# Sums of squares for two norms: seven of eight chunks added by GpSimd, TensorE sums that and the last chunk

## The chip, the cores and the metric

One Trainium2 chip, all 8 cores. Each core computes 128 of the 1024 tokens and holds a window of earlier ones for itself; the cores don't talk to each other. The metric is device microseconds of the slowest core, lower is better.

## The reference, cut to what matters

Two layers. Layer 0 mixes tokens with attention, layer 1 with a causal convolution of 31 taps over gated channels. Both end in the same way, and each RMS norm needs the sum of squares over the 1024 channels of a token:

```
h = rmsnorm(x, pre_norm_g[i])
y = branch(h)                              # attention or convolution
x = x + rmsnorm(y, post_norm_g[i])
x = x + (p[i] @ ple_w_proj[i]) * sigmoid(x @ ple_w_gate[i])
```

The convolution branch is `a, b, z = split(h @ w_in)`, `u = conv(a * sigmoid(b))`, `silu(layernorm(u)) * silu(z) @ w_out`. All is float32. The change concerns two of the sums of squares: the one of the pre-norm of layer 1 (x as layer 0 leaves it, called x2 in the kernel), and the one of the post-norm of layer 1 (y, the output of the convolution branch).

## The kernel before, in words

Channels lie on partitions, in KC = 8 chunks of 128; tokens lie along the free dimension. Layer 0's end and the convolution's input work on NQ = 160 tokens (128 own ones and 32 ahead of them, which the convolution reaches back to), everything behind the convolution on OWN = 128. The function `tail` holds all that follows the attention's output products. It is written as one program for each engine, in an order written out by hand, and the engines wait for each other by semaphores. An engine runs its own instructions strictly in that order.

A sum over channels is a sum over partitions, so TensorE makes it: it multiplies a matrix of ones by the squares of one chunk and accumulates eight such products in a PSUM bank. ScalarE makes the squares, and takes the square root from the bank (`rstd`); VectorE takes the reciprocal.

The order of the work, with the names that matter:

- Gates of layer 0. TensorE multiplies eight chunks of the gate (`multiply_two` for chunks 0 and 1, `multiply` for the others, 16 matmul instructions a chunk). ScalarE takes the sigmoid (`gate_sigmoid`, L1530), VectorE multiplies and adds it to x (`gated`, L1677 and L1682): this is x2. `square_x2` on ScalarE then squares the chunk (L1535) and makes x2 times gain (L1536). TensorE adds the squares of chunk c - 2 behind gate chunk c (`add_x2_squares`, L1427), chunk 6 behind them all, and chunk 7 inside the next products. ScalarE loads a table for the square root between the squares of chunks 6 and 7.
- Convolution's input. For each chunk a pair of products, b and a. The first pair uses x2 times gain before the root is known, and VectorE scales the result; `squares_at` = 4 puts the addition of the last chunk's squares behind the first five of its eight steps. The second pair needs the scaled input y (L1699), and with it the root.
- Convolution. The taps are shared: ScalarE multiplies 10 or 13 (L1547), GpSimd adds those up (L1642), VectorE does the others (L1742 to L1747). TensorE makes the later b, a and z products meanwhile.
- Output of layer 1. Eight chunks of output products ("out", 1, c). VectorE copies chunks 0 to 5 to SBUF (L1651) and ScalarE squares them (L1510); ScalarE squares chunks 6 and 7 from PSUM (L1514) and copies them (L1515), with the table load for the square root between the two. TensorE adds the squares of chunk c - 2 behind output chunk c (`add_squares`, L1423), chunk 6 behind them all, then makes one embedding product (L1416, read by ScalarE at L1524), and adds chunk 7. ScalarE's root is L1520 (`post_std`). VectorE and GpSimd do the post-norm (`post_norm`), and the gates of layer 1 follow.

The weights come in a stream of 512 KB blocks into 8 buffers; a load waits until the products that used its buffer eight blocks earlier are done (L179). GpSimd's program in `tail` is the post-norm of layer 0 for two chunks (L1627, L1629), the tap adds, and the post-norm of layer 1 for two chunks.

Of the kernel before, what the change touches and what calls it, by code (L numbers as in the profile page):

```python
# [23 lines left out]
ALU = mybir.AluOpType  # L24
# [5 lines left out]
KC = DM // P  # L30
# [89 lines left out]
def wait(eng, sem, value):  # L120

    if value > 0:
        eng.wait_ge(sem, value)
# [1113 lines left out]
def tail(nc, a, keep):  # L1237
# [4 lines left out]
    N = (NQ, OWN)  # L1242
    FIRST = USED[W_OUT[0]] - 1
    with ExitStack() as ctx:
# [39 lines left out]
        s_mul = [m.sem(f"gate_times_pp{l}") for l in range(2)]  # L1284
        s_x2 = [m.sem(f"x2_done{l}") for l in range(2)]
        s_psq = m.sem("x2_squared")
        s_pssq = m.sem("x2_squares_added")
        s_pstd = m.sem("pre_std")
        s_prstd = m.sem("pre_rstd")
# [76 lines left out]
        with nc.Block() as block:  # L1366
# [13 lines left out]
            @block.tensor  # L1380
            def _(pe):
                def start(*job):
                    i = place[job]
                    if i >= NRING:
                        pe.wait_ge(*read(*jobs[i - NRING]))
                    return ring[i % NRING]

                def multiply(blk, job, n, moving):

                    w.wait_raw(pe, blk)  # L1390
                    out = start(*job)
                    for k in range(KC):
                        last = pe.matmul(out[:, 0:n], w.whole(blk, k), moving[:, k, :], start=k == 0, stop=k == KC - 1)  # L1393
                    last.then_inc(w.s_mm, 1)

                def multiply_two(blks, two, n, moving, ready, squares_at=None):

                    for blk in blks:
                        w.wait_raw(pe, blk)
                    outs = [start(*job) for job in two]  # L1400
                    for k in range(KC):
                        pe.wait_ge(*ready(k))
                        for blk, out in zip(blks, outs):
                            last = pe.matmul(out[:, 0:n], w.whole(blk, k), moving[:, k, :], start=k == 0, stop=k == KC - 1)  # L1404
                            if k == KC - 1:
                                last.then_inc(w.s_mm, 1)
                        if k == squares_at:
                            add_x2_squares(KC - 1)

                def embedding(l, c):  # L1410
                    out = start("pp", l, c)
                    if c == 0:
                        pe.wait_ge(*((keep.s_pw0, 32), (s_pw1, 32))[l])
                    for k in range(2):
                        weights = keep.pw0[k] if l == 0 else pw1[:, k, :]
                        last = pe.matmul(out[:, 0:N[l]], weights[:, c * P:(c + 1) * P], p_in[l][:, k, :], start=k == 0, stop=k == 1)  # L1416
                    last.then_inc(s_ppmm[l], 1)

                def add_squares(l, n):

                    c = SQUARES_ORDER[l][n]
                    pe.wait_ge(s_sq[l], n + 1)
                    pe.matmul(bank_post[:, 0:N[l]], keep.ones[:], squares[:, c, 0:N[l]], start=n == 0, stop=n == KC - 1).then_inc(s_ssq[l], 1)  # L1423

                def add_x2_squares(c):
                    pe.wait_ge(s_psq, c + 1)
                    pe.matmul(bank_pre[:, 0:NQ], keep.ones[:], squares[:, c, :], start=c == 0, stop=c == KC - 1).then_inc(s_pssq, 1)  # L1427

                def add_mean(c):
                    pe.wait_ge(s_cv, c + 1)  # L1430
                    pe.matmul(bank_mean[:, 0:OWN], keep.ones[:], cv[:, c, :], start=c == 0, stop=c == KC - 1).then_inc(s_mean, 1)

                def add_variance(half):
                    pe.wait_ge(s_csq, half + 1)
                    for c in range(KC)[halves[half]]:
                        last = pe.matmul(bank_var[:, 0:OWN], keep.ones[:], cvsq[:, c, :], start=c == 0, stop=c == KC - 1)  # L1436
                    last.then_inc(s_var, 1)

                def conv_z(c):
                    multiply(W_Z + c, ("z", 1, c), OWN, y[:, :, HALO:NQ])  # L1440

                for c in range(KC // 2):
                    embedding(0, c)
                for n in range(KC):
                    add_squares(0, n)
                for c in range(KC // 2, KC):
                    embedding(0, c)
                for c in range(PP1_EARLY):
                    embedding(1, c)
                multiply_two([W_GATE[0] + c for c in range(2)], [("gate", 0, c) for c in range(2)], NQ, x, lambda k: x1_done(0, k))  # L1450
                for c in range(2, KC):
                    multiply(W_GATE[0] + c, ("gate", 0, c), NQ, x)
                    add_x2_squares(c - 2)
                add_x2_squares(KC - 2)
                for c in range(KC):
                    blks, two = [W_AB + 2 * c + i for i in range(2)], [(kind, 1, c) for kind in ("b", "a")]
                    if c == 0:

                        multiply_two(blks, two, NQ, xg, lambda k: (s_xg, k + 1), 4)
                    elif c == 1:  # L1460
                        multiply_two(blks, two, NQ, y, lambda k: (s_h, k + 1))
                    else:
                        for blk, job in zip(blks, two):
                            multiply(blk, job, NQ, y)
                    if c >= 3:
                        add_mean(c - 3)

                for c in range(4):
                    conv_z(c)
                add_mean(KC - 3)  # L1470
                conv_z(4)
                add_mean(KC - 2)
                conv_z(5)
                add_mean(KC - 1)
                conv_z(6)
                for half in range(2):
                    add_variance(half)
                conv_z(7)
                multiply_two([W_OUT[1] + c for c in range(2)], [("out", 1, c) for c in range(2)], OWN, cv, lambda k: (s_g, k + 1))
                for c in range(2, KC):  # L1480
                    multiply(W_OUT[1] + c, ("out", 1, c), OWN, cv)
                    add_squares(1, c - 2)
                add_squares(1, KC - 2)
                embedding(1, PP1_EARLY)
                add_squares(1, KC - 1)
                for c in range(PP1_EARLY + 1, KC):
                    embedding(1, c)
                own = x[:, :, 0:OWN]
                multiply_two([W_GATE[1] + c for c in range(2)], [("gate", 1, c) for c in range(2)], OWN, own, lambda k: x1_done(1, k))
                for c in range(2, KC):  # L1490
                    multiply(W_GATE[1] + c, ("gate", 1, c), OWN, own)

            @block.scalar
            def _(act):
# [8 lines left out]
                def y_square(l, c):  # L1503

                    n = N[l]
                    if l == 1:
                        act.wait_ge(s_pssq, KC)
                    if c < DVE_NORM:
                        act.wait_ge(s_y[l], c + 1)
                        act.activation(squares[:, c, 0:n], y[:, c, 0:n], ACT.Square).then_inc(s_sq[l], 1)  # L1510
                    else:
                        source = y_source(l, c)
                        act.wait_ge(*product("out", l, KC - 1 if l == 0 else c))
                        act.activation(squares[:, c, 0:n], source, ACT.Square).then_inc(s_sq[l], 1)  # L1514
                        act.activation(y[:, c, 0:n], source, ACT.Copy, scale=chan[:, (POST0, POST1)[l], c:c + 1]).then_inc(s_yact[l], 1)  # L1515

                def post_std(l):
                    n = N[l]
                    act.wait_ge(s_ssq[l], KC)
                    act.activation(rstd[:, 0:n], bank_post[:, 0:n], ACT.Sqrt, scale=1.0 / DM, bias=keep.consts[:, 3:4]).then_inc(s_std[l], 1)  # L1520

                def pp_read(l, c):
# [48 lines left out]
                        square_x2(c - 1)  # L1571
                load_table(ACT.Sqrt)
                square_x2(KC - 1)
                act.wait_ge(s_pssq, KC)
                act.activation(rstd[:], bank_pre[:, 0:NQ], ACT.Sqrt, scale=1.0 / DM, bias=keep.consts[:, 3:4]).then_inc(s_pstd, 1)
                load_table(ACT.Sigmoid)
                for c in range(KC + 1):
# [40 lines left out]
            def _(pool):  # L1618
# [11 lines left out]

                pool.memset(warm[:], 1.0).then_inc(s_warm0, 1)  # L1631
                post_norm(0)
                for c in range(KC):

                    sums = acc[c % 2]
# [6 lines left out]
                        pool.tensor_tensor(sums[n % 2][:], sums[n % 2][:], tap[g % len(tap)][:], ALU.add).then_inc(s_padd, 1)  # L1642
                    pool.wait_ge(s_padd, chunk_added(c) - 1)
                    pool.tensor_tensor(sums[0][:], sums[0][:], sums[1][:], ALU.add).then_inc(s_padd, 1)
                post_norm(1)

            @block.vector
# [283 lines left out]
```

## Time and profile before

| | us |
|---|---|
| median of 2 runs | 615.1 |
| the runs | 613.65 and 616.54 |
| the profiled execution, its own time | 613.81 |
| its span, slowest core (core 1) | 612.0 |
| spans of the eight cores | 607.9 to 612.0 |
| convolution, from its first VectorE tap to the last join, core 1 | 519.7 to 565.4 |

The span runs from the first to the last instruction of a core; the execution's own time has some 1.8 us around it. All times in the rows below are microseconds from the start of the span of the core named, core 1 if none is. A fp32 product is shown as two matmul instructions. In the chain of waits each piece begins where the one before it ended; in the timelines an instruction has its own start and duration, and successive ones on an engine overlap a little.

### The profile page before, as it was taken

Reading aid. Unit: us, or ns where it says so; the run is one execution under the profiler, and the core shown is the slowest. Engines: PE = TensorE matmul, PEld = TensorE weight load, DVE = VectorE, ACT = ScalarE, POOL = GpSimd, SP = SyncE. Lnnn points to the kernel's source line nnn. Section 1 sums busy time; section 2 is a strip of 40 time slices with the busy share of each in tenths; the row PEclk is TensorE's granted clock in tenths of the full one; section 3 lists DMA queues with packets and bytes.
Section 4 is the critical chain, followed back from the end, with each engine's and each line's share of the span. In section 5 each row is a group of like instructions: output and inputs, shape, how many; then the busy total and the mean of one; then the engine's idle time right before and its main releaser. Section 6 shows DMA issues by size and latency. Waiting matters only on the chain. (4 is left out here: it accounts for less than half of the span.)

```text
span 612.0 us, 12573 instructions; the slowest of 8 cores (607.9 to 612.0 us)
## 1 busy us (share of the span) xinstructions
PE 593.6 (97%) x4786; PEld 554.6 (91%) x4786; DVE 380.2 (62%) x955; ACT 267.6 (44%) x689; POOL 199.2 (33%) x219
## 2 busy tenths in 40 slices
PE   8999999999999999999999999998999899998988
PEld 6599899899899999999999989998889898987887
DVE  3768693694595496397387477453553334999432
ACT  5753244243335326316306315247550444888531
POOL 4428334325326316315325335000000100897010
PEclk9999999999999999999999999999999999999989
DMA  8966018008008107206305405355678946866561
GB/s 247 304 165 174 26 42 227 9 7 240 31 2 228 48 0 194 84 0 174 105 0 140 137 1 138 104 157 153 193 209 265 304 151 182 257 216 203 174 211 35
DMA packets 24876, 84.75 MB, mean 138 GB/s; under 512 B 3056, under 2 KB 4848, under 8 KB 24688
## 3 DMA queue, kind: packets, MB, share of 16 engines
q1 hardware_dynamic: 24816, 83.94, 46.9%
q8 instruction: 39, 0.64, 0.4%
q14 instruction: 21, 0.17, 0.1%
HBM read 83.41 MB, written 0.52 MB: 137 GB/s over the span
## 5 line engine op out<-in xcount | busy, mean ns | idle before, releaser
L148 PE MATMUL all_bank_p<-layer_h_hi,all_w_hi 128*128 128x336 f32 (+2 forms) x488 | 167.4, 343 | 1.1 <-DVE layer_h_lo L1127 1.1
L150 PE MATMUL all_bank_p<-layer_h_hi,all_w_lo 128*128 128x336 f32 (+2 forms) x488 | 161.2, 330 | 0.0
L149 PE MATMUL all_bank_p<-layer_h_lo,all_w_hi 128*128 128x336 f32 (+2 forms) x488 | 161.1, 330 | 0.0
L196 POOL TENSOR_TENSOR all_w_lo<-all_w_raw,all_w_hi 128x1024 fp32r<-128x1024 f32 x38 | 90.5, 2382 | 129.5 <-ACT all_w_hi L190 129.5
L148 PEld LDWEIGHTS all_bank_p<-layer_h_hi,all_w_hi 128*128 128x128 f32 x488 | 91.6, 188 | 10.4 <-issue 4.5
L150 PEld LDWEIGHTS all_bank_p<-layer_h_hi,all_w_lo 128*128 128x128 f32 x488 | 91.6, 188 | 5.7
L149 PEld LDWEIGHTS all_bank_p<-layer_h_lo,all_w_hi 128*128 128x128 f32 x488 | 91.7, 188 | 4.8
L830 ACT ACTIVATE at_x_or_values_and_prob<-at_x_or_values_and_prob,at_bias 128x520 f32<-128x520 f32 x32 | 23.4, 730 | 132.8 <-DVE at_bias L1083 132.8
L1018 DVE TENSOR_TENSOR at_rope_parts_or_mixed<-all_bank_p,all_sin 64x160 f32<-64x160 f32 (+3 forms) x120 | 70.1, 585 | 1.6
L959 POOL TENSOR_TENSOR at_keys<-at_rope_parts_or_mixed 128x512 f32<-128x512 f32 (+1 forms) x32 | 34.7, 1095 | 72.7 <-DVE at_rope_parts_or_mixed L1018 72.7
L1015 DVE TENSOR_TENSOR at_rope_parts_or_mixed<-all_bank_p,all_cos 128x512 f32<-128x512 f32 (+2 forms) x38 | 28.0, 736 | 44.3 <-PE all_bank_p L150 38.6
L520 PE MATMUL all_bank_p<-all_h_queries,all_w_raw 128*128 128x160 f32 x352 | 50.5, 300 | 0.0
L520 PEld LDWEIGHTS all_bank_p<-all_h_queries,all_w_raw 128*128 128x128 f32 x352 | 48.3, 190 | 0.0
L1642 POOL TENSOR_TENSOR ta_acc<-ta_acc,ta_tap 128x128 f32<-128x128 f32 x85 | 35.5, 453 | 35.7 <-ACT ta_tap L1547 35.6
L842 ACT ACTIVATE at_x_or_values_and_prob<-all_bank_t,at_rstd_of_keys 128x80 f32<-128x80 f32 (+1 forms) x128 | 30.9, 323 | 36.0 <-PE all_bank_t L570 35.8
L190 ACT ACTIVATE all_w_hi<-all_w_raw 128x1024 fp32r<-128x1024 f32 x40 | 42.1, 1053 | 3.4 <-DMA all_w_raw<-w 2.9
L1747 DVE SCALAR_TENSOR_TENSOR all_bank_o<-ta_u,all_chan,all_bank_o 128x128 f32<-128x128 f32 x131 | 35.8, 349 | 0.0
L850 ACT ACTIVATE at_deep_prob<-all_bank_t,at_rstd_of_keys 64x20 f32<-64x20 f32 x128 | 34.9, 272 | 1.2
L1631 POOL MEMSET ta_warm<- 128x1 f32 x1 | 0.1, 98 | 96.9 <-POOLq L448 96.9
L1547 ACT ACTIVATE ta_tap<-ta_u,all_chan 128x128 f32<-128x128 f32 x85 | 30.0, 395 | 0.6 <-POOL ta_acc L1642 0.3
L1090 DVE TENSOR_SCALAR at_x_or_values_and_prob<-at_x_or_values_and_prob,at_den 128x456 f32<-128x456 f32 x32 | 27.7, 866 | 1.1
L825 ACT ACTIVATE at_v_turned_in<-at_v_turned_in 128x64 f32<-128x64 f32 x16 | 4.1, 257 | 54.5 <-PE all_bank_p L150 30.4
(270 smaller groups left out, 1079.2 us busy)
## 6 DMA issues: line engine op xcount, KB each, us to landing
all_w_raw<-w SPq DMA_DIRECT2D x136, 512.0 KB, 5.5
all_w_raw<-xt SPq DMA_DIRECT2D x8, 512.0 KB, 4.3
at_x_or_values_and_prob<-xk SPq DMA_DIRECT2D x5, 512.0 KB, 8.8
ta_pp_weights<-pw SPq DMA_DIRECT2D x1, 1024.0 KB, 6.1
all_h_queries<-xq SPq DMA_DIRECT2D x1, 640.0 KB, 11.2
all_cos<-xk SPq DMA_DIRECT2D x1, 512.0 KB, 13.1
all_sin<-xk SPq DMA_DIRECT2D x1, 512.0 KB, 13.8
at_deep_prob<-xk SPq DMA_DIRECT2D x1, 512.0 KB, 15.4
```

The costliest lines, as they stand in the source:

```text
L148: pe.matmul(out, lhs[0], rhs[0], start=first, stop=False)
L149: pe.matmul(out, lhs[0], rhs[1], start=False, stop=False)
L150: return pe.matmul(out, lhs[1], rhs[0], start=False, stop=last)
L190: act.activation(self.hi[n % NW][:], self.raw[SPLIT[n] % NRAW][:], ACT.Copy).then_inc(self.s_hi, 1)
L196: eng.tensor_tensor(self.lo[n % NW][:], self.raw[SPLIT[n] % NRAW][:], f(self.hi[n % NW][:]), ALU.subtract).then_inc(self.s_lo, 1)
L520: last = pe.matmul(out[:, 0:NQ], w.whole(i, k), keep.hq[:, k, :], start=k == 0, stop=k == KC - 1)
L842: act.activation(probT[0:rows, s % 2, i * NROW:(i + 1) * NROW], bank_t[0:rows, at + i * NROW:at + (i + 1) * NROW], ACT.Copy, scale=rcol[0: ...
L850: last = act.activation(to, source, ACT.Copy, scale=rcol[rows, r:r + 1])
L959: pool.tensor_tensor(keys[g][:, to], cos_part, sin_part, ALU.add).then_inc(s_rot, 1)
L1018: last = dve.tensor_tensor(by_sub_residue(sin_part[there, 0:n], c), by_age(src[here, 0:n], c), sin[here], ALU.mult)
L1642: pool.tensor_tensor(sums[n % 2][:], sums[n % 2][:], tap[g % len(tap)][:], ALU.add).then_inc(s_padd, 1)
L1747: dve.scalar_tensor_tensor(dst, src, wk, dst, ALU.mult, ALU.add).then_inc(s_dtap, 1)
```

## The change

Squares of chunks 1 to 6 are added by GpSimd to those of chunk 0, in place, one after the other, as ScalarE finishes them. TensorE then sums over channels twice only: the buffer of chunk 0, which holds the sum of seven chunks, and chunk 7. For x2 both stand behind the fifth step of the first pair of convolution inputs, where chunk 7 stood alone. For the output of layer 1 the first stands behind the last output chunk, the second behind the embedding product as before.

```
@@ tensor
                         if k == squares_at:
+                            add_x2_squares(0)
                             add_x2_squares(KC - 1)
...
-                    pe.matmul(bank_post[:, 0:N[l]], keep.ones[:], squares[:, c, 0:N[l]], start=n == 0, stop=n == KC - 1).then_inc(s_ssq[l], 1)
+                    pe.matmul(bank_post[:, 0:N[l]], keep.ones[:], squares[:, c, 0:N[l]], start=l == n == 0, stop=n == KC - 1).then_inc(s_ssq[l], 1)
+
+                def add_most_squares():
+
+
+                    pe.wait_ge(s_yadd, KC - 2)
+                    pe.matmul(bank_post[:, 0:OWN], keep.ones[:], squares[:, 0, 0:OWN], start=True, stop=False).then_inc(s_ssq[1], 1)
 
                 def add_x2_squares(c):
-                    pe.wait_ge(s_psq, c + 1)
+                    if c == 0:
+                        pe.wait_ge(s_xadd, KC - 2)
+                    else:
+                        pe.wait_ge(s_psq, c + 1)
...
                 for c in range(2, KC):
                     multiply(W_GATE[0] + c, ("gate", 0, c), NQ, x)
-                    add_x2_squares(c - 2)
-                add_x2_squares(KC - 2)
...
                 for c in range(2, KC):
                     multiply(W_OUT[1] + c, ("out", 1, c), OWN, cv)
-                    add_squares(1, c - 2)
-                add_squares(1, KC - 2)
+                add_most_squares()
                 embedding(1, PP1_EARLY)
                 add_squares(1, KC - 1)
@@ scalar
-                        act.wait_ge(s_pssq, KC)
+                        act.wait_ge(s_pssq, 2)
...
-                    act.wait_ge(s_ssq[l], KC)
+                    act.wait_ge(s_ssq[l], (KC, 2)[l])
...
-                act.wait_ge(s_pssq, KC)
+                act.wait_ge(s_pssq, 2)
@@ gpsimd
                 post_norm(0)
+                for c in range(1, KC - 1):
+                    pool.wait_ge(s_psq, c + 1)
+                    wait(pool, s_xadd, c - 1)
+                    pool.tensor_tensor(squares[:, 0, :], squares[:, 0, :], squares[:, c, :], ALU.add).then_inc(s_xadd, 1)
...
+                for c in range(1, KC - 1):
+                    pool.wait_ge(s_sq[1], c + 1)
+                    wait(pool, s_yadd, c - 1)
+                    pool.tensor_tensor(squares[:, 0, 0:OWN], squares[:, 0, 0:OWN], squares[:, c, 0:OWN], ALU.add).then_inc(s_yadd, 1)
                 post_norm(1)
```

## Rows read from the trace of the kernel before

**Rows 1.** The page, busy time and share of the span by engine.

```profile
PE 593.6 (97%) x4786; PEld 554.6 (91%) x4786; DVE 380.2 (62%) x955; ACT 267.6 (44%) x689; POOL 199.2 (33%) x219
```

**Rows 2.** Chain of waits, end of the gates of layer 0: start, us, what.

```profile
498.20 0.27 PE all_bank_p L1427 x2
...
508.25 2.19 PE all_bank_t L1393 x16
...
511.04 0.54 PE all_bank_p L1427 x2
511.58 2.72 PE all_bank_s L1404 x20
...
514.61 0.41 ACT ta_rstd L1575
...
521.38 0.30 ACT ta_conv_sigmoid L1584
```

**Rows 3.** Chain of waits inside the convolution.

```profile
539.58 2.17 DVE all_bank_o L1747 x9
```

**Rows 4.** Chain of waits, output products of layer 1.

```profile
576.54 1.79 PE all_bank_t L1393 x16
578.33 0.22 PE all_bank_o L1423 x2
...
588.38 0.45 PE all_bank_o L1423 x4
588.82 0.46 PE all_bank_s L1416 x4
```

**Rows 5.** Timeline of ScalarE, end of the outputs; idle time before and its releaser in brackets.

```profile
586.46 0.28 ACT L1514 ACTIVATE ta_squares<-all_bank_t 128x128 f32<-128x128 f32 x1 [1.38 <-PE all_bank_t L1393]
...
588.47 0.28 ACT L1514 ACTIVATE ta_squares<-all_bank_t 128x128 f32<-128x128 f32 x1
588.65 0.36 ACT L1515 ACTIVATE ta_y<-all_bank_t,all_chan 128x128 f32<-128x128 f32 x1
589.31 0.28 ACT L1524 ACTIVATE ta_pp<-all_bank_s 128x128 f32<-128x128 f32 x1 [0.30 <-PE all_bank_s L1416]
589.53 0.37 ACT L1520 ACTIVATE ta_rstd<-all_bank_o,all_consts 128x128 f32<-128x128 f32 x1
```

**Rows 6.** Timeline of TensorE, first pair of the last gates: core 1, then core 5.

```profile
592.71 5.67 PE L1404 MATMUL all_bank_s<-all_h_queries,all_w_raw 128*128 128x128 f32 x32 [1.87 <-DVE all_h_queries L1670]
...
594.01 4.09 PE L1404 MATMUL all_bank_s<-all_h_queries,all_w_raw 128*128 128x128 f32 x32 [1.87 <-DVE all_h_queries L1670]
```

**Rows 7.** Timeline of ScalarE, squares of x2, chunks 6 and 7.

```profile
510.66 0.33 ACT L1535 ACTIVATE ta_squares<-ta_x 128x160 f32<-128x160 f32 x1
...
512.73 0.32 ACT L1535 ACTIVATE ta_squares<-ta_x 128x160 f32<-128x160 f32 x1
```

**Rows 8.** Timeline of GpSimd, two-input operations of the two post-norms.

```profile
487.99 0.60 POOL L1627 TENSOR_TENSOR ta_y<-ta_y,ta_rstd 128x160 f32<-128x160 f32 x1
...
590.97 0.45 POOL L1627 TENSOR_TENSOR ta_y<-ta_y,ta_rstd 128x128 f32<-128x128 f32 x1 [26.39 <-DVE ta_rstd L1657]
```

**Rows 9.** Timeline of VectorE, post-norm of layer 0, with GpSimd busy and without.

```profile
486.87 1.35 DVE L1665 SCALAR_TENSOR_TENSOR ta_y<-ta_y,all_chan,ta_rstd 128x160 f32<-128x160 f32 x2
...
490.06 0.37 DVE L1665 SCALAR_TENSOR_TENSOR ta_y<-ta_y,all_chan,ta_rstd 128x160 f32<-128x160 f32 x1
```

**Rows 10.** Timeline of VectorE, last gate chunk of layer 0.

```profile
510.80 0.32 DVE L1677 TENSOR_TENSOR ta_sigmoid<-ta_sigmoid,ta_pp 128x160 f32<-128x160 f32 x1 [1.63 <-ACT ta_sigmoid L1530]
511.16 0.45 DVE L1682 TENSOR_TENSOR ta_x<-all_h_queries,ta_sigmoid 128x160 f32<-128x160 f32 x1
```

**Rows 11.** Windows: span, busy time by engine, granted clock, DMA share, GB/s.

```profile
594.00:595.00 1.00, 1.00 (x6) 1.00 (x6) 0.89 (x5) 0.00 (x0) 0.00 (x0) 0.50 0.00 0
577.00:589.00 12.00, 12.00 (x110) 12.00 (x110) 1.16 (x4) 4.02 (x12) 0.00 (x0) 1.00 0.87 273
```

**Rows 12.** The page, weight loads: count, size, median us to landing.

```profile
all_w_raw<-w SPq DMA_DIRECT2D x136, 512.0 KB, 5.5
```

More of the change, by code:

```diff
@@ L1286, in tail @@
         s_psq = m.sem("x2_squared")
+        s_xadd = m.sem("x2_squares_added_by_pool")
+        s_yadd = m.sem("y_squares_added_by_pool1")
         s_pssq = m.sem("x2_squares_added")
```

## The prediction

> **What bounds the kernel now.** I read the page first. TensorE is busy nearly all of the span [rows 1], but the change touches a handful of its matmuls in the last fifth, so the average says little. What matters is, in each of the two places, which wait ends last. For that I read the chain of waits, then the timelines of ScalarE, VectorE and GpSimd beside it.
>
> First place, the gates of stage one. The chain runs through TensorE alone: a gate chunk takes 2.17 to 2.19 us, and behind each from the third on comes one addition of squares, 0.27 us [rows 2]. Behind the last gate chunk (it ends at 508.25 + 2.19 = 510.44) the chain leaves TensorE: the addition of chunk 6 can't start before 511.04, when ScalarE has squared that chunk. The first 20 matmuls of the convolution's input (2.72) and the addition of chunk 7 follow, and at 514.61 ScalarE takes the root [rows 2]. The reader should see that the additions and the wait lie in series with the root, the VectorE work and the second pair of products, at whose end ScalarE starts the first taps at 521.38 [rows 2]. From there the taps rule: the chain stands on VectorE's runs of nine [rows 3]. A convolution that starts earlier ends earlier by as much, unless something else is late.
>
> Second place, the output products of stage two. The chain is TensorE again: a chunk takes 1.79, an addition 0.22, then an embedding product 0.46 ahead of the last addition [rows 4]. ScalarE's root follows at 589.53 [rows 5], VectorE's post-norm after it, then the last gates at 592.71 [rows 6].
>
> **The change, part by part.**
> (1) x2 squares on TensorE. Before, eight additions; after, two, both inside the first pair of convolution inputs. Five of those that go (chunks 0 to 4) lay ahead of the end of gate chunk 7: 5 x 0.27 = 1.35. From that end to the start of the pair's products, 511.58 - 510.44 = 1.14 go altogether: the addition of chunk 5, the wait for ScalarE's square of chunk 6, and the addition of chunk 6 with its slower start of 0.54 [rows 2]. One addition, of the summed chunk, is new behind the 20 matmuls: 0.27. Sum: 1.35 + 1.14 - 0.27 = 2.22 us.
>
> Is anything else late then? Gate 7 now ends at 509.09. ScalarE's order (square 6 at 510.66, a table load, square 7 at 512.73 with 0.32 [rows 7]) hangs on the gate's end and moves by 1.35: square 7 is done at 511.70. TensorE comes to it at 509.09 + 2.72 + 0.27 = 512.08. It doesn't wait, by 0.38. GpSimd gets the square of chunk 6 at 511.00 - 1.35 = 509.65.
>
> (2) The six GpSimd adds of 128 x 160. The trace of before has no such add, but it has two-input GpSimd operations of this shape that took up to 0.60, in the post-norm of stage one [rows 8]. The five first adds have a gate chunk of 2.17 each and run beside it. Only the sixth could show: 509.65 + 0.60 and some 0.1 of handover gives 510.35, while TensorE asks for the sum at 509.09 + 2.72 = 511.81. I take 0 with a cover of about 1.4 us. GpSimd has nothing else queued behind: its next work is the first tap adds, after 521.38 less the shift. The new wait on TensorE has the rest of the convolution inputs queued behind it, and ScalarE's root waits for that.
>
> (3) What the adds do to VectorE. Two VectorE operations that ran beside a GpSimd one took 1.35 together, 0.67 each; alone the same took 0.37 [rows 9]. So a collision costs 0.3. In each gate chunk the new add starts about 0.6 behind the sigmoid, just where VectorE writes x2 (511.16 for chunk 7 [rows 10]). But VectorE sat idle for 1.63 ahead of this chunk's work [rows 10], and ScalarE squares chunk 7 only behind its table load, 512.73 against an x2 that ended at 511.61. 0.3 more is hidden in 1.1. I take 0. If each of the six fell on the path, it would be 6 x 0.3 = 1.8.
> The Trainium skill (SBUF — State Buffer, section "SBUF: two separate sides") says the port pair that VectorE and GpSimd share is an exclusive lock for a whole instruction, so that a VectorE operation with two SBUF inputs blocks fully behind a GpSimd operation. That speaks against the change; rows 9 agree that the two collide. By it x2 would come a whole add late, which the same 1.1 us hides for the last chunk.
>
> (4) y squares on TensorE, stage two. Again eight additions become two. Five went ahead of the end of output chunk 7 (5 x 0.22 = 1.10), and of the two behind it one is left (0.22): TensorE reaches the last addition 1.32 earlier, at 588.82 + 0.46 - 1.32 = 587.96 [rows 4]. ScalarE, though, moves by less. Its square of chunk 6 hangs on the end of output chunk 6, with only four additions ahead of it: 4 x 0.22 = 0.88 earlier, 586.46 - 0.88 = 585.58. Behind it, in program order, come a copy, a table load and the square of chunk 7, 2.01 later as now (588.47 - 586.46): 587.59 to 587.87 [rows 5]. So the last addition is just about not held up. Then ScalarE copies chunk 7 and reads the embedding product; today it waits 0.30 for that product [rows 5], then it won't. Square 7 to its successor 0.18, copy 0.36, read 0.22: the root starts at 588.35 instead of 589.53. Gain 1.18: the last 0.14 of TensorE's 1.32 is lost to ScalarE.
>
> (5) The six GpSimd adds of 128 x 128. A GpSimd operation of this shape took 0.45 [rows 8]. The last one starts behind square 6 (585.86 + 0.1) and ends at some 586.4; TensorE asks at 588.38 - 1.10 = 587.28. Cover 0.9. VectorE only copies y in these chunks, and is done before the square that the add waits for. 0 again.
>
> (6) Other edits. The start flag, semaphores and ScalarE's wait counts cost nothing that a row shows; the waits are met long before. Weights: in the output stage one 512 KB block is used per 1.79 instead of 2.01, so 293 GB/s where the window now shows 273 at 0.87 [rows 11]. Eight buffers give each block seven chunks, 12.5 us, for a landing of 5.5 [rows 12]. I take 0; if the loads kept today's pace, the gates' blocks have the post-norm to catch up.
>
> **Sum.** 2.22 + 1.18 = 3.40 us. The profiled execution took 613.81 for a span of 612.0, 1.81 lie around it: 610.4 by it. It lies 1.29 below the median of the two runs (615.1), and the runs are 2.9 apart. The forecast for the median is 615.1 - 3.4 = **611.7 us**, 0.55% faster: by itself inside the 2% that a measurement of this kernel can tell from no change.
>
> **Rivals.**
> - Only the second place pays: the convolution, which lasts from 521 to 565 and is VectorE's, takes back what its start gains (loads, tap adds, TensorE's bank waits). For it: VectorE's runs of nine fill it [rows 3]. Against: it starts on TensorE's products [rows 2]. 615.1 - 1.18 = 613.9.
> - The clock. In the profiled execution the last gates' first pair took 5.67 on core 1, where TensorE had sat idle 1.87 before it, and 4.09 on core 5 after the same idle time [rows 6]; the granted clock in the former was 0.50, the 1.2 GHz level [rows 11]. The idle time ahead of the gates stays at 1.87 by my sum (both its ends move by about 1.2), so I expect the same lottery among cores. A drop more in the slowest core gives 611.7 + 1.58 = 613.3, one less 610.1.
> - The other side, slower than before: the twelve adds stand in VectorE's way on the path. At 0.3 each this is 3.6, and the sum is 615.3; at a whole add, 6 x 0.6 + 6 x 0.45 = 6.3, it is 618.0. It decides once x2 of a chunk comes later than ScalarE's next work for it, that is once 1.1 us of cover are used up at chunk 7. Against: that cover, and the 1.63 of idle time per chunk [rows 10].
> - The change doesn't do what it says: GpSimd's chain arrives later than TensorE asks, and the wait replaces the additions. It would take an add of 2 us instead of 0.6 to begin to cost, and 4.2 us to eat the gain of the first place. Then 613.9 to 615.
>
> **How the numbers follow.** Forecast 0.62; only the second place 0.12; one clock drop more 0.14, one less 0.06; VectorE blocked 0.03; GpSimd late 0.03. Runs of one kernel lie 1.5 to either side of the median [the table of times], so the range goes from 609.3 (611.7 less 1.5 and the bounds of the small terms) to 614.4 (the case of 613.9 with some of that spread). No case with any weight leaves 602.8 to 627.4: within 2% 0.96, faster 0.02, slower 0.02.
>
> **What would show it.** In the profile after: two additions of 160 columns, directly behind 20 matmuls, with no idle time of TensorE ahead of the first pair; the root's start 2.2 closer to the start of the gates; six GpSimd adds of some 0.5 to 0.6 one gate chunk apart; x2 operations that grew from 0.45 to about 0.75 without moving anything; output chunks 1.79 apart; the root of stage two 1.2 closer to the first output product, with a wait at ScalarE gone. The prediction is wrong if TensorE waits at either sum, if the convolution grows, or if the x2 or output stage starts to be held by loads.

## The result and the profile after

| | before | changed |
|---|---|---|
| median, us | 616.54 (13 runs) | 612.04 (14 runs) |
| lowest, us | 613.56 | 609.81 |
| profiled execution, span of the slowest core | 612.0 (core 1) | 613.1 (core 5) |

The ratio is 0.9936, 95% interval 0.9914 to 0.9958: 0.64% less, or some 3.9 us, between 2.6 and 5.3. Within the 2% it is "the same", but it is clear of noise. (One execution of the kernel before, 676.84, fell in a slow state and is left out of the ratio; without it the median before is 615.71.)

The span of the profiled execution after is longer than that before. So the first lesson is to compare stretches of one core, not spans. The spans of the changed kernel:

```profile
core 4: 604.7 us, clock 1.000
core 5: 613.1 us, clock 0.991
```

8.4 us lie between two cores that run the same program. I cut each core's trace at four points: the first matmul of the first gates, ScalarE's root of the pre-norm, the first output product, ScalarE's root of the last post-norm. The stretches, worked out from the starts in the timelines, least and most of the eight cores:

| stretch, us | before | changed |
|---|---|---|
| R: first post-norm's root to first gates | 3.97 to 6.69 | 3.75 to 9.38 |
| A: first gates to pre-norm's root | 23.09 to 24.15 | 20.85 to 21.27 |
| B: that root to the first output product | 58.10 to 58.13 | 58.09 to 58.14 |
| C: first output product to last post-norm's root | 16.80 to 16.81 | 15.63 to 15.64 |
| last gates' first pair | 4.09 or 5.46 to 5.68 | 4.08 or 5.66 to 5.70 |

Where nothing else disturbs A it is 23.10 before (six cores) and 20.85 after. A lost 2.25, C 1.16 to 1.17, B nothing. R and the first pair of the last gates scatter by core, and from one execution to the next: the changed kernel profiled once more (e8 below) had R between 3.76 and 5.91. The adds begin behind R, and the pair takes its short or its long value in both kernels, so neither is read as an effect of it.

The chain of waits after, core 5, the stretch A (start, us, what); it answers to [rows 2].

```profile
500.49 4.35 PE all_bank_t L1395 x32
...
509.18 4.35 PE all_bank_t L1395 x32
513.53 2.72 PE all_bank_s L1406 x20
516.25 0.56 PE all_bank_p L1439 x4
...
516.83 0.41 ACT ta_rstd L1584
...
523.60 0.30 ACT ta_conv_sigmoid L1593
```

The gate chunks now stand back to back, two in 4.35 where two with their additions took 4.89. The chain doesn't leave TensorE until the root: the piece on ScalarE ahead of the addition of chunk 6 is gone, and the two additions (x4, 0.56) follow the 20 matmuls at once.

What GpSimd and VectorE do beside it, timelines of core 5, last chunks; they answer to [rows 8, 10].

```profile
512.00 0.53 POOL L1645 TENSOR_TENSOR ta_squares<-ta_squares 128x160 f32<-128x160 f32 x1 [1.65 <-ACT ta_squares L1544]
514.17 0.52 POOL L1645 TENSOR_TENSOR ta_squares<-ta_squares 128x160 f32<-128x160 f32 x1 [1.65 <-ACT ta_squares L1544]
```

```profile
513.90 0.33 DVE L1694 TENSOR_TENSOR ta_sigmoid<-ta_sigmoid,ta_pp 128x160 f32<-128x160 f32 x1 [1.07 <-ACT ta_sigmoid L1539]
514.26 0.74 DVE L1699 TENSOR_TENSOR ta_x<-all_h_queries,ta_sigmoid 128x160 f32<-128x160 f32 x1
```

The adds are 2.17 apart, one gate chunk, and GpSimd is idle for 1.65 ahead of each but the first. The last ends at 514.69; TensorE's addition starts at 516.08. The x2 operation, 0.45 before, takes 0.74 in each chunk with an add beside it, and VectorE still sits idle 1.07 ahead of the next.

The second place, chain of waits and ScalarE's timeline of core 5; they answer to [rows 4, 5].

```profile
578.75 3.57 PE all_bank_t L1395 x32
...
585.90 3.57 PE all_bank_t L1395 x32
589.47 0.22 PE all_bank_o L1432 x2
589.69 0.45 PE all_bank_s L1419 x4
590.14 0.41 PE all_bank_o L1426 x2
...
590.58 0.38 ACT ta_rstd L1529
```

```profile
587.78 0.28 ACT L1523 ACTIVATE ta_squares<-all_bank_t 128x128 f32<-128x128 f32 x1 [1.15 <-PE all_bank_t L1395]
...
588.34 1.28 ACT L1510 ACT_TABLE_LOAD   x1
...
589.74 0.26 ACT L1523 ACTIVATE ta_squares<-all_bank_t 128x128 f32<-128x128 f32 x1
589.89 0.36 ACT L1524 ACTIVATE ta_y<-all_bank_t,all_chan 128x128 f32<-128x128 f32 x1
590.18 0.28 ACT L1533 ACTIVATE ta_pp<-all_bank_s 128x128 f32<-128x128 f32 x1
590.58 0.37 ACT L1529 ACTIVATE ta_rstd<-all_bank_o,all_consts 128x128 f32<-128x128 f32 x1
```

TensorE's timelines at this place, core 1 before, then core 5 after:

```profile
588.66 0.61 PE L1416 MATMUL all_bank_s<-ta_p_in,ta_pp_weights 128*128 128x128 f32 x4
589.11 0.39 PE L1423 MATMUL all_bank_o<-ta_squares,all_ones 128*128 128x128 f32 x2
```

```profile
589.53 0.61 PE L1419 MATMUL all_bank_s<-ta_p_in,ta_pp_weights 128*128 128x128 f32 x4
590.05 0.49 PE L1426 MATMUL all_bank_o<-ta_squares,all_ones 128*128 128x128 f32 x2
```

Before, the last addition began 0.45 behind the start of the embedding product, now 0.52, and it takes 0.49 instead of 0.39. In a stream it would have begun at 589.53 + 0.45 = 589.98; but the square of chunk 7, behind the table load, ends only at 590.00, and TensorE begins again at 590.05. In the chain the addition takes 0.41, not 0.22. The embedding product is read at 590.18, so the root at 590.58 waits for TensorE's addition and not for ScalarE's own queue.

Last, why core 5 is long. TensorE's timeline, around the first gates and at the last ones; the second row answers to [rows 6].

```profile
492.48 1.58 PE L1419 MATMUL all_bank_s<-ta_p_in,ta_pp_weights 128*128 128x128 f32 x8 [3.22 <-DMA ta_p_in<-p]
...
593.75 5.70 PE L1406 MATMUL all_bank_s<-all_h_queries,all_w_raw 128*128 128x128 f32 x32 [1.87 <-DVE all_h_queries L1687]
```

Four embedding products of stage two stand ahead of the first gates, and their input arrives late: 3.22 of idle time here, from none on core 4 to 3.86 on core 7. The eight matmuls behind it took 1.58, on core 2 after an idle time of 0.71 they took 1.13. Against core 1 before, core 5 is 1.87 later at its first root, 2.18 longer in R, 1.83 shorter in A (its gates began at the lower clock) and 1.16 shorter in C. With what little the rest adds this is 1.1, the difference of the two spans.

### The profile page after: what moved, and what is told of

It reads as the page before. It is cut to its first block and busy times, and to the rows that moved or that the text cites. A ratio compares the mean times of both kernels' runs of the same rounds, so it can differ in the third digit from the quotient of the medians.

```text
span 613.1 us, 12547 instructions; the slowest of 8 cores (604.7 to 613.1 us)
## 1 busy us (share of the span) xinstructions
PE 592.5 (97%) x4762; PEld 553.8 (90%) x4762; DVE 381.8 (62%) x955; ACT 268.3 (44%) x689; POOL 203.7 (33%) x231
```

## The experiments

e5 and e6 are one execution each; the others were repeated beside the kernel before, e1 to e4 on one chip, e5 to e8 on another. The spans of cores scatter with R and the clock, so each theory is judged by the stretches first, and by the ratio second. The stretches over the eight cores; in e2 cores 2 and 3, in e4 cores 6 and 7 are left out, as their clock was lower in the last fifth (granted 0.81, C 18.43 there). The expectations of e1 and e2 count from, or to, the end of a first pair of chunks: 4.51 less than A here (18.6, 16.3), 3.81 less than C (13.0, 11.8), 3.81 more than B (61.9).

| run | A | B | C | ratio to before, interval |
|---|---|---|---|---|
| e1 x2 alone | 20.84 to 21.21 | 58.10 to 58.13 | 16.80 | 0.9949 (0.9921 to 0.9977) |
| e2 y alone | 23.09 to 23.32 | 58.12 to 58.13 | 15.63 to 15.64 | 0.9981 (0.9936 to 1.0027) |
| e3 VectorE adds | 20.85 to 21.52 | 58.11 to 58.13 | 15.63 to 15.64 | 0.9944 (0.9907 to 0.9982) |
| e4 embeddings late | 21.15 to 21.16 | 58.10 to 58.14 | 15.63 to 15.64 | 0.9923 (0.9889 to 0.9958) |
| e5 two extra adds | 20.85 to 21.33 | 58.11 to 58.14 | 15.63 to 15.64 | one execution |
| e6 six extra adds | 23.09 to 23.20 | 58.10 to 58.87 | 15.63 to 15.64 | one execution |
| e7 e4 and the table load ahead | 21.14 to 21.16 | 58.10 to 58.14 | 15.48 to 15.49 | 0.9870 (0.9845 to 0.9896) |
| e8 the changed kernel again | 20.85 to 21.07 | 58.10 to 58.14 | 15.63 to 15.64 | 0.9932 (0.9912 to 0.9953) |

**One place at a time.** e1 undoes the second place:

```
+                    add_squares(1, c - 2)
+                add_squares(1, KC - 2)
-                add_most_squares()
...
-                for c in range(1, KC - 1):
-                    pool.wait_ge(s_sq[1], c + 1)
-                    wait(pool, s_yadd, c - 1)
-                    pool.tensor_tensor(squares[:, 0, 0:OWN], squares[:, 0, 0:OWN], squares[:, c, 0:OWN], ALU.add).then_inc(s_yadd, 1)
```

> Only the squares of x2 are added by GpSimd; the second place (squares of y) is as in the kernel before. Theory A (both places lie in series with the end): from the first output pair to the root of stage two as before, 13.0 us; from gate chunk 2 to the root of the pre-norm 16.3 instead of 18.6; the whole 2.2 us less than before, ratio 0.9964. Rival B (the convolution takes the first place's gain back): ratio 1.000, and the stretch from the pre-norm's root to the first output product grows from 61.9 to some 64.

e2 undoes the first:

```
-                            add_x2_squares(0)
...
+                    add_x2_squares(c - 2)
+                add_x2_squares(KC - 2)
...
-                for c in range(1, KC - 1):
-                    pool.wait_ge(s_psq, c + 1)
-                    wait(pool, s_xadd, c - 1)
-                    pool.tensor_tensor(squares[:, 0, :], squares[:, 0, :], squares[:, c, :], ALU.add).then_inc(s_xadd, 1)
```

> Only the squares of y are added by GpSimd; the first place (squares of x2) is as in the kernel before. Theory A: from the first output pair's end to the root of stage two 11.8 instead of 13.0; 1.2 us less than before, ratio 0.998. Rival B: this place carries all of the gain, ratio 0.994.

TensorE's timelines of core 1, first e1, then e2, at the end of the gates:

```profile
508.29 2.88 PE L1406 MATMUL all_bank_s<-ta_x_times_gain,all_w_raw 128*128 128x160 f32 x20
511.00 0.71 PE L1439 MATMUL all_bank_p<-ta_squares,all_ones 128*128 128x160 f32 x4
```

```profile
513.37 0.54 PE L1435 MATMUL all_bank_p<-ta_squares,all_ones 128*128 128x160 f32 x2 [0.35 <-ACT ta_squares L1542]
513.74 2.88 PE L1406 MATMUL all_bank_s<-ta_x_times_gain,all_w_raw 128*128 128x160 f32 x20
516.46 0.43 PE L1435 MATMUL all_bank_p<-ta_squares,all_ones 128*128 128x160 f32 x2
```

e1 has A short and C long, e2 the reverse, and each stretch takes the value it has in the changed kernel: the two gains are independent and add. B is the same in both, so rival B of e1, that the convolution takes the first gain back, is out. e2's ratio alone is inconclusive: the interval holds 0.998 and 1.000 alike; it is its stretch C, 15.6 against 16.8, that shows the gain. It doesn't exclude the 0.994 of the rival either; what does is A, which in this run is 23.09 as before.

**The adds on VectorE.**

```
                 for c in range(KC):
                     gated(0, c)
+                    if c >= 2:
+                        dve.wait_ge(s_psq, c)
+                        wait(dve, s_xadd, c - 2)
+                        dve.tensor_tensor(squares[:, 0, :], squares[:, 0, :], squares[:, c - 1, :], ALU.add).then_inc(s_xadd, 1)
```

and likewise behind `y_copy(1, c)`; GpSimd's loops go.

> The changed kernel with the twelve adds on VectorE instead of GpSimd, each behind VectorE's own work of the next chunk. Theory A (the adds are hidden wherever they are done): adds of 0.3 us instead of 0.5, x2 operations back at 0.45 from 0.74, and both stretches as in the changed kernel within 0.1; ratio to before 0.993 to 0.995. Rival C (the port shared by the two engines costs time on the path): 0.5 us or more faster than the changed kernel in the first stretch.

VectorE's timeline of core 2, last gate chunk:

```profile
511.63 0.33 DVE L1686 TENSOR_TENSOR ta_sigmoid<-ta_sigmoid,ta_pp 128x160 f32<-128x160 f32 x1 [1.20 <-ACT ta_sigmoid L1539]
512.00 0.45 DVE L1691 TENSOR_TENSOR ta_x<-all_h_queries,ta_sigmoid 128x160 f32<-128x160 f32 x1
512.28 0.32 DVE L1704 TENSOR_TENSOR ta_squares<-ta_squares 128x160 f32<-128x160 f32 x1
```

The x2 operation is back at 0.45 and an add takes 0.32 instead of 0.52; A on the six cores whose gates ran at the full clock, and C on all, don't move by a hundredth. The collision was real, 0.29 each, and free. The Trainium skill (GPSIMD Engine Reference, section "4.1 Engine selection") wants elementwise adds on VectorE, as GpSimd is about twice as slow; the durations here, 0.52 against 0.32, lean that way, and the stretches show that in this place the choice is worth nothing.

**How long is the cover?** Idle adds on GpSimd, into a buffer that nobody reads, ahead of the sixth add; n = 2 and n = 6:

```
                 for c in range(1, KC - 1):
                     pool.wait_ge(s_psq, c + 1)
                     wait(pool, s_xadd, c - 1)
+                    if c == KC - 2:
+                        for i in range(n):
+                            wait(pool, s_idle, i)
+                            pool.tensor_tensor(idle[:], idle[:], squares[:, c, :], ALU.add).then_inc(s_idle, 1)
```

> The changed kernel with two idle adds of 128 x 160 on GpSimd ahead of the sixth add of x2's squares, into a buffer that nothing reads. They delay the sixth by 2 x 0.6 = 1.2 us. Theory A (a cover of 1.4 us stands between the sixth add and TensorE's addition): the stretch from the first gates to the pre-norm's root stays at 20.85, at most 20.95. Rival (GpSimd's chain is already the last to arrive): the stretch grows by 1.2.

> As the run with two, with six idle adds: the sixth comes 6 x 0.6 = 3.6 us later. Theory A: 3.6 - 1.4 = 2.2 us show, TensorE stands still by as much ahead of the addition, and the stretch from the first gates to the pre-norm's root grows from 20.85 to some 23.1, what it was before the change. Rival (something else hides it): it stays under 22.

GpSimd and TensorE of core 1, n = 2:

```profile
509.42 1.13 POOL L1653 TENSOR_TENSOR ta_idle<-ta_idle,ta_squares 128x160 f32<-128x160 f32 x2 [1.65 <-ACT ta_squares L1547]
510.50 0.52 POOL L1654 TENSOR_TENSOR ta_squares<-ta_squares 128x160 f32<-128x160 f32 x1
```

```profile
511.33 0.71 PE L1442 MATMUL all_bank_p<-ta_squares,all_ones 128*128 128x160 f32 x4
```

and n = 6:

```profile
509.27 3.52 POOL L1653 TENSOR_TENSOR ta_idle<-ta_idle,ta_squares 128x160 f32<-128x160 f32 x6 [1.65 <-ACT ta_squares L1547]
512.74 0.52 POOL L1654 TENSOR_TENSOR ta_squares<-ta_squares 128x160 f32<-128x160 f32 x1
```

```profile
513.31 0.81 PE L1442 MATMUL all_bank_p<-ta_squares,all_ones 128*128 128x160 f32 x4 [1.97 <-POOL ta_squares L1654]
```

With two, the sixth add ends at 511.02, still 0.31 ahead of TensorE's addition, and A stays at 20.85 on six cores; of the other two one has 20.86, and core 3, at the lower clock in its gates, 21.33. With six it is 23.10, and TensorE's 1.97 of idle time has GpSimd as its releaser: the rival in which the new wait replaces the additions, made on purpose. 3.5 us of delay less a cover of 1.4 plus 0.1 for the slower restart (additions of 0.81 instead of 0.71) is 2.2, measured 2.25. On cores 4 and 5 matmuls behind the idle time ran at the lower clock (granted 0.50 from 516 to 517), and B grew by 0.7 there: an idle TensorE can cost a second time.

**What the profile after pointed to.** R scatters because four embedding products wait for their input ahead of the first gates, while TensorE sits idle 1.87 ahead of the last gates. e4 moves them there, by one constant:

```
-        PP1_EARLY = KC // 2
+        PP1_EARLY = 0
```

> The changed kernel with all eight embedding products of stage two behind the output products (before: four of them ahead of the first gates, where TensorE waits for the transfer of their input, 0.4 to 3.9 us by core). Theory A on top of the change: the first gates start as their input is ready, some 2 to 3 us earlier in the slow cores; four embeddings more (1.8 us) fill the 1.87 us in which TensorE sat idle ahead of the last gates, and the half clock there, which came in six of eight cores of the changed kernel and costs 1.6, doesn't come. 3 to 4.5 us less than the changed kernel: ratio to before 0.986 to 0.989. Rival D (the embeddings delay the last gates, or TensorE, idle ahead of the first ones, falls to half clock there): within 1 us of the changed kernel, 0.992 to 0.995.

(The expectation counts six cores with half the clock ahead of the last gates in the changed kernel; the timelines have five, cores 0, 1, 3, 5 and 7.)

e7 adds the table load one chunk earlier:

```
                 for c in SQUARES_ORDER[1]:
                     y_square(1, c)
-                    if c == KC - 2:
+                    if c == KC - 3:
                         load_table(ACT.Sqrt)
```

> The kernel with all embedding products late, and ScalarE's table load for the second root moved from between the squares of chunks 6 and 7 to ahead of that of chunk 6, where ScalarE sits idle 1.1 us. Theory A (TensorE's gain in the second place is cut short by ScalarE's square of chunk 7): from the first output pair to the root 15.5 instead of 15.63. Rival: the table load delays the square of chunk 6 and with it GpSimd's last add; 15.63 or more. In the total 0.1 us can't be told; 3 to 4.5 us less than the changed kernel, ratio to before 0.986 to 0.989.

> The changed kernel, unaltered, on the chip of the run with the table load moved. Ratio to before 0.994, as found; the kernel with late embeddings is 3 to 4.5 us below it if theory A holds, within 1 us if the embeddings only moved their cost.

e4: R is 3.66 to 3.67 on every core, A 21.15, and the first pair of the last gates, 4.08 or 4.09 on six cores, has at most 0.10 of idle time before it. So far theory A. But cores 6 and 7 had a lower clock through the last fifth in this execution (spans 611.2, the other six 604.6 to 606.4), and the ratio, 0.9923, missed the expected 0.986 to 0.989: it is what rival D gave, and its interval overlaps that of e3. Seven of the eight executions of e4 behind the ratio had at least one such pair of cores (mean clock 0.981 to 0.984); the eighth took 608.23. On the same chip the kernel before met it in 6 of 24, e3 in 4 of 9, e1 in none of 10. Whether a TensorE without its gap draws this lower clock stays open. The same edit in e7, beside e8 on the other chip, met it in none of four executions and gave 607.55 against 611.2 us: ratios to before 0.9870 and 0.9932, intervals that don't touch. TensorE's timeline of e4, core 5, the last embedding products and the last gates:

```profile
586.64 1.06 PE L1419 MATMUL all_bank_t<-ta_p_in,ta_pp_weights 128*128 128x128 f32 x8
587.79 4.09 PE L1406 MATMUL all_bank_s<-all_h_queries,all_w_raw 128*128 128x128 f32 x32
```

ScalarE's timeline of e7, core 6, end of the outputs:

```profile
580.54 1.28 ACT L1510 ACT_TABLE_LOAD   x1
...
581.95 0.26 ACT L1523 ACTIVATE ta_squares<-all_bank_t 128x128 f32<-128x128 f32 x1
...
583.46 0.28 ACT L1523 ACTIVATE ta_squares<-all_bank_t 128x128 f32<-128x128 f32 x1 [1.00 <-PE all_bank_t L1395]
...
584.32 0.37 ACT L1529 ACTIVATE ta_rstd<-all_bank_o,all_consts 128x128 f32<-128x128 f32 x1
```

The square of chunk 7 now waits for TensorE, 1.00, instead of for the table. C is 15.48 on all cores but one at 15.49, where e4 has 15.63: the 0.15 was the table load's. What the rival of e7 said is there too, but covered: counted from the first output product, GpSimd's last add ends 0.25 later than in the changed kernel, still 0.46 ahead of TensorE's demand. The spans of e7, for comparison with those above:

```profile
core 1: 604.1 us, clock 0.999
...
core 6: 605.2 us, clock 1.000
```

All eight cores lie within 1.1 us. From e8 to e7 the slowest core gained by the sum of the stretches: its core 0 had R 5.66 (now 3.67: 1.99), a first pair of 5.67 (now 4.09: 1.58) and 15.64 in C (now 15.48: 0.16), and A is 0.30 longer, as the first gates start while their input still arrives chunk by chunk. That is 3.4; between the medians it is 3.65. (The two profiled spans lie further apart, 609.8 and 605.2, as core 0 of e8 reached its first root late, at 487.06.) e7 is the fastest kernel of this study, some 8 us below the one before.

## Why the prediction was right, and the step in it that wasn't

- (1) x2 squares on TensorE, 2.22: measured 2.25 in A, alone in e1 too. Right in each term: five additions off the gates, 1.14 behind the last gate, one addition new. Square 7 was not waited for; it was done 0.19 ahead of its addition where 0.38 was forecast (516.16, and 516.08 + 0.27).
- (2) GpSimd's six adds at 0, cover "about 1.4": the last add ended 1.39 ahead of TensorE's addition (514.69 and 516.08), and took 0.52, inside the bound of 0.60. Shown by e5 (1.1 us more delay costs nothing) and e6 (3.5 cost 2.25).
- (3) Collisions at 0.3: x2 operations went from 0.45 to 0.74, on six of the eight chunks. Hidden, as forecast: e3 takes them away and gains nothing. The Trainium skill (SBUF — State Buffer, section "SBUF: two separate sides") has the later operation wait for the whole of the other. The trace agrees in part: x2 started 0.09 behind the add's start and ended 0.31 behind its end, where a full wait and then its own 0.45 would be 0.45 behind it.
- (4) y squares, 1.18: measured 1.16 to 1.17 in C, alone in e2. The size held, a step of it did not, and that the size held is luck. I had ScalarE's own queue (copy of chunk 7, read of the embedding product) as what sets the root. In the profile the read was done earlier, at 590.18, and the root waited for TensorE's last addition, which square 7 had held until 590.05 and which cost 0.41 instead of 0.22 after that short stop. I had written that the addition is "just about not held up": it was, by some 0.07 and a slow restart. The slip is in how I read the two times. I set TensorE's time out of the chain, 587.96, against ScalarE's time out of a timeline, 587.87; but a piece of the chain begins where the one before it ends, and the instruction's own start lies 0.17 earlier (589.11 against 588.82 + 0.46 = 589.28). In timeline terms TensorE comes at 589.11 - 1.32 = 587.79, and square 7 is late by 0.08. ScalarE's queue I had too long: from the start of square 7 to the read of the embedding product it took 0.44 (589.74 to 590.18) and not 0.18 + 0.36 = 0.54, so that the queue alone would have let the root start at about 590.18 + 0.22 = 590.40, and not at 590.58. The two errors, a wait left out and a queue made too long, nearly cancel. The cause of the wait is the table load ahead of square 7, and e7 shows it: with the load moved, C is 0.15 shorter, the last of TensorE's 1.32 (16.80 - 15.48).
- (5) and (6) at 0: the adds of 0.45 end at 588.59, 0.72 ahead of TensorE's demand at 589.31 (forecast 0.9, with the same 0.17 between chain and timeline); B, which holds the weight loads' effect on the convolution, is unchanged, and output chunks are 1.79 apart, so no load is late.
- Sum 3.40; by the stretches 3.41 to 3.42. Measured in the whole, 3.9 with an interval of 2.6 to 5.3. The forecast of 611.7 stands against 612.04. That it comes so close is in part luck: the median before, which I took as 615.1 from two runs, is 615.71 in twelve, and the ratio is known to 1.3 us either way. It is the stretches that bear the sum out.
- The rivals. "Only the second place pays" is out by B and e1. "VectorE blocked" and "GpSimd late" are out by e3 and e5. The clock was as forecast a lottery: four of eight cores before, five after, one of six in e2, four or five in the others but e4 and e7, which have none, always behind an idle time of 1.87 or 1.88. It doesn't tell the kernels apart, but it widens the scatter of a single span by 1.6.
- What I didn't see as a lever: the wait for the embedding input ahead of the first gates. It stood in the trace of before as an idle time of TensorE of up to 2.57, and is worth as much, together with the gap of 1.87 that could take the work in, as the change itself: 3.65 with the table load's 0.15, on one of the two chips.

## What to carry to other kernels

Work taken off the engine in the chain is worth what the chain loses, and no more: count the instructions ahead of each later release separately, for an engine further down the chain (here ScalarE's square of chunk 7) may be released by fewer of them. Put the moved work where its producer paces it, one add per chunk beside a longer product, and price the cover of the last one, as only this one can be late. When the cores of one program differ by more than the change is worth, cut the trace of each core into stretches: here they repeat to some 0.02 us wherever clock and inputs are the same, and the spans scatter by 8. And when two engines race to within 0.1 us, take both times from timelines: the chain's pieces lie 0.17 later here than the instructions' own starts.

## What the runs showed of the hardware

- An idle time of TensorE of 1.87 to 1.88 ahead of the last gates was followed by the full clock (pair of products in 4.09) on some cores and by the lower of the two levels (granted 0.50, pair in 5.45 to 5.70) on others, in the same execution of the same program. With the gap filled by embedding products, the pair took 4.08 or 4.09 on all eight cores of e7 and on six of e4; the other two of e4 (4.44) had a lowered clock all through the last fifth.
- Two neighbouring cores can run at a granted 0.81 while others of their die keep 1.00: in e4 cores 6 and 7 from 560 us on, core 4 not. Their C was 18.43 instead of 15.63.
- Additions (one or two matmul pairs) behind a stop of TensorE took 0.10 to 0.11 longer, behind each of the three stops read here: 0.49 instead of 0.39 behind 0.07 (128 columns), 0.54 instead of 0.43 behind 0.35 (160 columns, before), 0.81 instead of 0.71 behind 1.97 (two of 160 columns, e6).
- GpSimd's adds in a row, each waiting for the one before, took 3.52 for six of 160 columns, 0.59 each; a single one shows as 0.52.
